# A hybrid decoder step on eight cores: key chunks ahead of the pool units, gate weights ahead of rows, constants in one transfer

## The edit

In PHASE1 two chunks of the third key pair (`Kc 2 0`, `Kc 2 1`) come ahead of all pool and query units. In PHASE2 and PHASE3 the gates, scores and maps stand in another order, and the lists of ScalarE and VectorE are written anew. Key units get a semaphore of their own for "high products done". Ten small constants come in one transfer, and the four rotary tables and the lambdas in another. The gate weights N1+1 and N1+2 are issued ahead of rows 2 to 4, and N1+3 and N1+4 ahead of rows 5 to 7; the shuffle of the queries comes just before the wait for the second chunk. GpSimd shuffles the keys of pair 0 before it makes `hf`, not after.

```diff
-PHASE1 = [("K", 0), ("sums",), ("Kc", 1, 0), ("rb", 0), ("rb", 1), ("Kc", 1, 1), ("rb", 2), ("Kc", 1, 2), ("u", 0),
-    ("Kc", 2, 0), ("u", 1), ("Kc", 2, 1), ("q", 0), ("u", 2), ("u", 3), ("q", 1), ("q", 2), ("q", 3), ("Kc", 2, 2),
-    ("Kc", 3, 0), ("q", 4), ("q", 5), ("q", 6), ("q", 7), ("Kc", 3, 1), ("Kc", 3, 2)]
-PHASE2 = [("S", 0), ("gate", 0), ("gate", 3), ("S", 1), ("gate", 1), ("T", 0), ("gate", 2), ("S", 2), ("gate", 4),
-    ("T", 1), ("gate", 5), ("V", 0), ("S", 3), ("AX", 0), ("V", 1), ("T", 2), ("O", 0), ("gate", 7), ("O", 1),
...
+PHASE1 = [("K", 0), ("sums",), ("Kc", 1, 0), ("rb", 0), ("rb", 1), ("Kc", 1, 1), ("rb", 2), ("Kc", 1, 2),
+    ("Kc", 2, 0), ("Kc", 2, 1), ("q", 0), ("u", 0), ("u", 1), ("u", 2), ("Kc", 2, 2), ("q", 1), ("q", 2), ("q", 3),
+    ("q", 4), ("u", 3), ("Kc", 3, 0), ("q", 5), ("q", 6), ("q", 7), ("Kc", 3, 1), ("Kc", 3, 2)]
+PHASE2 = [("S", 0), ("gate", 1), ("S", 1), ("gate", 3), ("gate", 0), ("S", 2), ("T", 0), ("gate", 2), ("S", 3),
+    ("gate", 4), ("T", 1), ("gate", 5), ("V", 0), ("AX", 0), ("V", 1), ("S", 4), ("T", 2), ("gate", 7), ("O", 0),
...
+HIGH_NO = [sum(not p and u[0][0] != "k" for p, u in zip(IS_PLAIN[:j + 1], UNITS)) for j in range(len(UNITS))]
...
-            return unit_done(j) if j < 2 else (s_hid, SPLIT_NO[j] - 1)
+            if UNITS[j][0][0] == "k":
+                return unit_done(j) if j < 2 else (s_khi, UNITS[j][1])
+            return s_hid, HIGH_NO[j]
...
-            sp.dma_start(g_mix[:], t_in["g_mix"]).then_inc(s_gmix, 16)
+            sp.dma_start(columns[:], t_in["c_columns"]).then_inc(s_cols, 16)
...
-            for name, t in (("c_cos", cos_k), ("c_sin", sin_k), ("c_cos_own", cos_o), ("c_sin_own", sin_o)):
-                sp.dma_start(t[:], t_in[name]).then_inc(s_tab, 16)
+            sp.dma_start(tables[:], t_in["c_tables"]).then_inc(s_tab, 16)
...
-            for name, t in (("g_mlp", g_mlp), ("g_final", g_fin), ("pool_scale", p_scale), ("g_subln", g_sub),
-                            ("c_iota", iota), ("c_half", half), ("c_csel", csel), ("c_map", cmap)):
-                sp.dma_start(t[:], t_in[name]).then_inc(s_cols, 16)
-            sp.dma_start(page_i[:], t_in["page_row"].to_broadcast([P, PAGES])).then_inc(s_cols, 16)
-            sp.dma_start(lam_in[:], t_in["lambdas"].to_broadcast([P, 4, HD])).then_inc(s_lam_in, 16)
...
             for kt in range(KT):
                 c = -(-(kt + 1) * D * 4 // (KT * CH * 4)) - 1
+                if kt == 2:
+                    shuffle_queries()
                 sp.wait_ge(s_k, NC * (PAIRS - 1) + c + 1)
+                if kt in (2, 5):
+                    load(N1 + (1, 3)[kt // 5])
+                    load(N1 + (2, 4)[kt // 5])
                 sp.dma_start(n_raw[:, kt], t_in["x_keys_n"][kt]).then_inc(s_xin[kt], 16)
-                if kt == 1:
-                    shuffle_queries()
-                if kt in (0, 2, 4, 6):
-                    load(N1 + kt // 2)
-            for j in range(N1 + 4, len(UNITS)):
+                if kt == 0:
+                    load(N1)
+            for j in range(N1 + 5, len(UNITS)):
                 load(j)
...
-                    mm.then_inc(s_hid, 2)
+                    mm.then_inc(s_khi, 1)
...
+            shuffle_keys(0)
             pool.wait_ge(s_hsc, 1)
-            pool.wait_ge(s_gmix, 16)
+            pool.wait_ge(s_cols, 16)
             pool.tensor_tensor(hf[:], x_own[:, :, 0:NT], g_mix[:].unsqueeze(2).to_broadcast([P, KT, NT]), ALU.mult).then_inc(s_hf, 1)
-            shuffle_keys(0)
             shuffle_keys(1)
```

More of the change, by code:

```diff
@@ L61 @@
 UNIT = KT * P
+COLUMNS = (("g_mix", KT), ("g_mlp", KT), ("g_final", KT), ("pool_scale", NG), ("g_subln", 1), ("iota", 1), ("half", 2),
+           ("csel", HEADS), ("map", 2), ("page", 4))
+COLUMN_AT = {name: sum(n for _, n in COLUMNS[:i]) for i, (name, _) in enumerate(COLUMNS)}
+N_COLUMNS = sum(n for _, n in COLUMNS)
+N_TABLES = 2 * NK + 2 * NT + 4 * HD
 GATES = 2 * KT
@@ L66 @@
 KEPT = (0, 1, 3)
-PHASE1 = [("K", 0), ("sums",), ("Kc", 1, 0), ("rb", 0), ("rb", 1), ("Kc", 1, 1), ("rb", 2), ("Kc", 1, 2), ("u", 0),
-    ("Kc", 2, 0), ("u", 1), ("Kc", 2, 1), ("q", 0), ("u", 2), ("u", 3), ("q", 1), ("q", 2), ("q", 3), ("Kc", 2, 2),
-    ("Kc", 3, 0), ("q", 4), ("q", 5), ("q", 6), ("q", 7), ("Kc", 3, 1), ("Kc", 3, 2)]
-PHASE2 = [("S", 0), ("gate", 0), ("gate", 3), ("S", 1), ("gate", 1), ("T", 0), ("gate", 2), ("S", 2), ("gate", 4),
[4 rows of a table removed]
-PHASE3 = [("gate", 11), ("scores",), ("osq", 1), ("weights",), ("gate", 10), ("grp",), ("gate", 12), ("gate", 15),
-    ("pool", 0), ("gate", 14), ("obc", 1), ("osum",), ("gate", 13), ("osq", 2), ("pool", 1), ("pool", 2),
+PHASE1 = [("K", 0), ("sums",), ("Kc", 1, 0), ("rb", 0), ("rb", 1), ("Kc", 1, 1), ("rb", 2), ("Kc", 1, 2),
+    ("Kc", 2, 0), ("Kc", 2, 1), ("q", 0), ("u", 0), ("u", 1), ("u", 2), ("Kc", 2, 2), ("q", 1), ("q", 2), ("q", 3),
+    ("q", 4), ("u", 3), ("Kc", 3, 0), ("q", 5), ("q", 6), ("q", 7), ("Kc", 3, 1), ("Kc", 3, 2)]
+PHASE2 = [("S", 0), ("gate", 1), ("S", 1), ("gate", 3), ("gate", 0), ("S", 2), ("T", 0), ("gate", 2), ("S", 3),
[4 rows of a table added]
+PHASE3 = [("gate", 11), ("scores",), ("osq", 1), ("gate", 14), ("grp",), ("weights",), ("gate", 10), ("gate", 12),
+    ("pool", 0), ("gate", 15), ("obc", 1), ("gate", 13), ("osum",), ("pool", 1), ("pool", 2), ("osq", 2),
     ("pool", 3), ("attn", 0), ("attn", 1), ("attn", 2), ("attn", 3), ("attn", 4), ("attn", 5), ("attn", 6),
@@ L283, in v_unit @@
     return UNIT_NO[("V", h)]
[L287 to L301, removed]
[3 rows of a table removed]
[L305 to L310, removed]
[3 rows of a table removed]
[L314 to L319, removed]
-    ("split", 101), ("split", 102), ("relu", 7), ("split", 103), ("split", 104), ("split", 105), ("split", 106),
[L321 to L326, removed]
@@ new lines @@
+ACT_ITEMS = [("xc", 0), ("first", 0), ("xc", 1), ("first", 1), ("xc", 2), ("x", 1), ("x", 2), ("split", 0),
+    ("split", 1), ("x", 3), ("x", 4), ("x", 5), ("x", 6), ("x", 7), ("hsum",), ("split", 2), ("split", 3),
+    ("kept", 0, 0), ("kept", 0, 1), ("split", 4), ("split", 5), ("kept", 0, 2), ("split", 6), ("split", 7),
+    ("kept", 1, 0), ("kout", 0), ("kept", 1, 1), ("kept", 1, 2), ("h", 0), ("h", 1), ("split", 8), ("split", 9),
+    ("kout", 1), ("q", 0), ("u", 0), ("split", 10), ("u", 1), ("split", 11), ("u", 2), ("split", 12),
+    ("split", 13), ("split", 14), ("q", 1), ("q", 2), ("kout", 2), ("q", 3), ("q", 4), ("split", 15),
+    ("split", 16), ("u", 3), ("split", 17), ("split", 18), ("split", 19), ("kept", 3, 0), ("q", 5), ("q", 6),
+    ("q", 7), ("kept", 3, 1), ("ksmp", 0), ("xn", 0), ("xn", 1), ("lambdas",), ("gate", 1), ("xn", 2),
+    ("kept", 3, 2), ("exp", 0), ("xn", 3), ("exp", 1), ("kout", 3), ("map", 0), ("gate", 3), ("xn", 4),
+    ("gate", 0), ("exp", 2), ("gate", 2), ("gate", 4), ("xn", 5), ("xn", 6), ("xn", 7), ("map", 1), ("gate", 5),
[9 rows of a table added]
+    ("split", 45), ("O", 6), ("O", 7), ("osq", 1), ("gate", 11), ("sexp",), ("grp", 0), ("gate", 14), ("grp", 1),
+    ("grp", 2), ("awc",), ("split", 49), ("split", 50), ("split", 51), ("grp", 3), ("gate", 10), ("gate", 12),
+    ("gate", 15), ("gate", 13), ("split", 52), ("split", 53), ("ohl", 0), ("osmp",), ("ohl", 1), ("split", 54),
+    ("sig", 1), ("split", 55), ("split", 56), ("split", 57), ("split", 58), ("attn", 0), ("split", 59),
+    ("split", 60), ("attn", 2), ("split", 61), ("mg", 0), ("split", 62), ("split", 63), ("attn", 4), ("attn", 6),
+    ("mg", 2), ("mg", 4), ("split", 64), ("split", 65), ("split", 66), ("mg", 6), ("split", 67), ("split", 68),
+    ("split", 69), ("wo", 0), ("wo", 2), ("split", 70), ("split", 71), ("wo", 4), ("x1", 0), ("x1", 1), ("x1", 2),
+    ("split", 72), ("split", 73), ("wo", 6), ("x1", 3), ("split", 74), ("x1", 4), ("x1", 5), ("x1", 6), ("x1", 7),
+    ("up", 0), ("up", 2), ("split", 75), ("relu", 0), ("split", 76), ("split", 77), ("split", 78), ("split", 79),
+    ("up", 4), ("split", 80), ("up", 6), ("split", 81), ("split", 82), ("up", 8), ("split", 83), ("split", 84),
+    ("split", 85), ("up", 10), ("relu", 1), ("up", 12), ("relu", 2), ("up", 14), ("split", 86), ("split", 87),
+    ("split", 88), ("up", 16), ("relu", 3), ("up", 18), ("split", 89), ("split", 90), ("split", 91), ("up", 20),
+    ("split", 92), ("split", 93), ("split", 94), ("relu", 4), ("up", 22), ("up", 24), ("split", 95), ("split", 96),
+    ("up", 26), ("split", 97), ("relu", 5), ("up", 28), ("split", 98), ("split", 99), ("split", 100), ("up", 30),
+    ("split", 101), ("relu", 6), ("relu", 7), ("split", 102), ("split", 103), ("split", 104), ("split", 105),
+    ("split", 106), ("split", 107), ("split", 108), ("split", 109), ("down", 0), ("split", 110), ("split", 111),
+    ("split", 112), ("split", 113), ("split", 114), ("split", 115), ("split", 116), ("down", 1), ("down", 2),
+    ("split", 117), ("split", 118), ("split", 119), ("split", 120), ("split", 121), ("split", 122), ("split", 123),
```

(100 more changed lines are left out.)

42 lines of the change are left out of this document (removed), and 24 rows, old and new, of tables (ACT_ITEMS, DVE_ITEMS, PHASE2).

## The computation

```python
h = _rms_norm(x, p['g_mix'], RMS_EPS)
z = h @ p['w_in']                      # [pool u | q | k | v | gates]
u = z[..., :OFF_Q]
q = _rope(z[..., OFF_Q:OFF_K].reshape(B, T, N_HEADS, 2, HEAD_DIM), pos)
k = _rope(z[..., OFF_K:OFF_V].reshape(B, T, N_HEADS, 2, HEAD_DIM), pos)
v = z[..., OFF_V:OFF_G].reshape(B, T, N_HEADS, 2 * HEAD_DIM)
gate_pool = jax.nn.sigmoid(z[..., OFF_G:OFF_G + D_MODEL])
gate_attn = jax.nn.sigmoid(z[..., OFF_G + D_MODEL:])
...
o = _rms_norm(o, p['g_subln'], SUBLN_EPS) * (1.0 - lam_init)
merged = (gate_pool * (pool_out @ p['w_pool_proj'])
          + gate_attn * (o.reshape(B, T, D_ATTN) @ p['w_attn_proj']))
x = x + merged @ p['w_o']
h2 = _rms_norm(x, p['g_mlp'], RMS_EPS)
x = x + jnp.square(jax.nn.relu(h2 @ p['w_up'])) @ p['w_down']
```

## The kernel as it stood

| what | before |
|---|---|
| median of 3 runs, us (lowest, highest) | 440.82 (440.65, 441.31) |
| profiled execution, us | 441.0 |
| its span, slowest core, us | 439.2 |
| spans of the 8 cores, us | 432.2 to 439.2 |
| TensorE busy, us (share of the span) | 404.2 (92%) |
| VectorE busy, us | 331.3 (75%) |
| ScalarE busy, us | 239.4 (55%) |
| DMA, mean over the span | 208 GB/s |

### One profiled run, no edit

The page is one execution under the profiler, slowest core; times in us unless marked ns, Lnnn a source line. Parts: engine busy times, 40 slices in busy tenths (PEclk is TensorE's granted clock), DMA queues, the critical chain, the costliest instruction groups (busy, mean ns, idle before and its releaser), DMA issues.

```text
span 439.2 us, 8675 instructions; the slowest of 8 cores (432.2 to 439.2 us)
## 1 busy us (share of the span) xinstructions
PE 404.2 (92%) x3454; PEld 367.5 (84%) x3454; DVE 331.3 (75%) x532; ACT 239.4 (55%) x419; POOL 60.8 (14%) x91
## 2 busy tenths in 40 slices
PE   1999989989989679999999999799898999999994
PEld 0889768978887458988979989799787999999993
DVE  1895389946967749565566577578989999999894
ACT  4864171244223536533547324356948979989831
POOL 0003020440300303580000220102003000000000
PEclk9998999999999969999999999789969999999997
DMA  5787704665395995509473153985999999999401
GB/s 160 251 273 251 225 31 144 157 156 198 74 238 156 282 317 170 207 1 286 169 196 143 19 222 103 302 312 150 282 331 315 331 335 314 323 323 338 179 1 49
DMA packets 30391, 91.28 MB, mean 208 GB/s; under 512 B 5200, under 2 KB 9168, under 8 KB 30224
## 3 DMA queue, kind: packets, MB, share of 16 engines
q1 hardware_dynamic: 26960, 79.89, 57.2%
q0 software_dynamic: 3392, 10.85, 8.3%
HBM read 83.81 MB, written 2.19 MB: 196 GB/s over the span
## 4 chain that ended last, share of the span: by engine, by line
PE 77%; DVE 10%; issue 4%; DMA 4%; SPq 3%; ACT 1%; DVEq 0%; ACTq 0%
PE ps L832 21%; PE ps L825 11%; PE ps L839 10%; PE ps L1053 7%; PE ps L888 5%; PE ps L889 5%; PE ps L895 4%; DMA x_own<-in_x_own_t 4%; PE ps L1050 4%; PE ps L1019 4%; DVE w_lo L1468 3%; SPq L758 2%; PE ps L1034 1%; DVE h_own L1506 1%; DVE prob L1665 1%
## 5 line engine op out<-in xcount | busy, mean ns | idle before, releaser
L1468 DVE TENSOR_TENSOR w_lo<-w_raw,w_hi 128x1024 bf16<-128x1024 f32 (+1 forms) x110 | 129.2, 1218 | 11.0 <-ACT w_hi L1222 10.7
L1222 ACT ACTIVATE w_hi<-w_raw 128x1024 fp32r<-128x1024 f32 (+1 forms) x110 | 108.8, 1043 | 25.3 <-issue 12.8
L888 PE MATMUL ps<-x_hi,w_hi 128*128 128x342 f32 x144 | 47.6, 335 | 0.1
L1053 PE MATMUL ps<-weightsT,n_hi 128*128 128x512 f32 (+7 forms) x256 | 46.9, 320 | 0.0
L889 PE MATMUL ps<-x_lo,w_hi 128*128 128x342 f32 x144 | 46.4, 326 | 0.0
L1053 PEld LDWEIGHTS ps<-weightsT,n_hi 128*128 128x128 f32 x256 | 41.9, 190 | 4.5 <-issue 2.0
L832 PE MATMUL ps<-x_hl,w_hi 128*128 128x260 f32 x256 | 35.4, 289 | 1.4 <-DVE x_hl L1506 1.3
L825 PE MATMUL ps<-hf,w_raw 128*128 128x130 f32 x224 | 29.5, 288 | 6.9 <-issue 6.8
L825 PEld LDWEIGHTS ps<-hf,w_raw 128*128 128x128 f32 x224 | 27.7, 201 | 9.6 <-issue 9.6
L832 PE MATMUL ps<-ff_hl,w_hi 128*128 128x260 f32 x256 | 34.5, 287 | 0.0
L832 PEld LDWEIGHTS ps<-x_hl,w_hi 128*128 128x128 f32 x256 | 31.8, 188 | 2.0 <-DVE x_hl L1506 1.7
(11 more groups left out here) (243 smaller groups left out, 737.8 us busy)
## 6 DMA issues: line engine op xcount, KB each, us to landing
w_raw<-in_w_units SPq DMA_DIRECT2D x126, 512.0 KB, 12.3
k_raw<-k_rot POOLq DMA_DIRECT2D x32, 128.2 KB, 6.2
n_raw<-in_x_keys_n SPq DMA_DIRECT2D x8, 512.0 KB, 11.0
x_raw<-in_x_keys_t SPq DMA_DIRECT2D x7, 513.0 KB, 12.8
x_own<-in_x_own_t SPq DMA_DIRECT2D x1, 1032.0 KB, 17.2
w_raw<-in_w_first SPq DMA_DIRECT2D x4, 256.0 KB, 7.6
out_u_t<-u_all POOLq DMA_DIRECT2D x1, 576.0 KB, 8.8
out_k_t<-k_own POOLq DMA_DIRECT2D x4, 130.0 KB, 4.1
```

What stands on the lines that cost most here:

```text
L888: pe.matmul(out, hi_[:, w], x_hi[:, c, kt], start=kt == 0, stop=False)
L1053: mm = pe.matmul(out[:, :, RUN * kt:], n_hi[:, kt, d], at_hl[:, :, a0:a1], start=kt == 0, stop=False)
L1222: act.activation(w_hi[HI[j]][:, part], w_raw[RAW[j]][:, part], ACT.Copy).then_inc(s_whi, 1)
L1468: dve.tensor_tensor(w_lo[RAW[j]][:, part], w_raw[RAW[j]][:, part], w_hi[HI[j]][:, part].bitcast(F32), ALU.subtract).then_inc(s_wlo, 1)
```

## Timing with the edit

New time over old: 0.9869, so faster.

The kernel after took 435.62 us in the median (434.09 to 436.57), beside 441.06 us for the kernel before on the same chip: ratio 0.9869, 95% interval 0.983 to 0.9907. The forecast was 435.8 us. In a few executions one die or both run longer at a lower clock; the ratios and intervals leave these out, the medians do not.

What follows compares the result with a forecast made beforehand. The prediction took TensorE, busy for 92% of the span, to set the end, so only its idle and slow-clock stretches could be won. 1.6 + 3.4 = 5.0 us off 440.8 gave 435.8 us, range 430.5 to 440.5.

Steps and rivals of the forecast that it cites:

- 1.6 us for one wait: First own-row unit on TensorE: its wait for the scaled rows goes with two key chunks in front, 1.6 us.
- 3.4 us for gate weights: Plain gate units on TensorE: weights issued earlier land 3.7 to 5.5 us sooner; 3.4 of 6.8 us of waits booked.
- The own counter of keys touches no wait of TensorE: Key units' separate counter: claimed to touch no TensorE wait that the forecaster could see; nothing booked.
- the place of hf touches no wait: Where GpSimd makes hf: claimed to touch no TensorE wait that the forecaster could see; nothing booked.
- The two unexplained waits: Gates 1 and 2 on TensorE, 2.06 and 4.75 us without shown releaser: read as weights not landed, queued behind rows.
- the clock, which I had named and not booked: Granted clock of 0.90 in the stretch of the gate waits: may give back some 2 us more, not booked.
- The risk named: From 305 us on, VectorE's rewritten lists stall TensorE on weights' low parts some 7 us more; end near 443 us.
- The constants in fewer transfers touch no wait: Constants loaded in fewer transfers: claimed to touch no TensorE wait that the forecaster could see; nothing booked.

## Looking back

### Why the forecast came out right in size, and which of its steps were wrong

The forecast was 435.8 us, 5.0 us less than before: 1.6 us for one wait and 3.4 us for gate weights. Measured were 435.62 us. The largest part of the gain is another: the first phase between the row factors and the first scores is 6.4 us shorter (83.2 to 76.8 us in the mean of the cores), and a little over half of that is that the key units no longer share a counter with the others. With that counter alone put into the kernel before, this stretch falls by 3.4 us on every core and the time is 436.74 us, ratio 0.9911. The whole is a sum of seven parts, in means of the cores. The five gains of 12.7 us are the counter (3.4), the place of `hf` (1.6), the order of the first phase (1.4), the stretch before the first `AX` product (2.5) and the one behind the last (3.8). The two losses of 6.4 us are the start (3.8) and the stretch of the `AX` products (2.6). The forecast had two of the gains, one through key chunks that were not needed for it and one through a wait whose end was worth little by itself. That the sum came within 0.2 us of the measured time is luck.

- "The own counter of keys touches no wait of TensorE." Wrong: it is worth 3.4 us. The profile had five waits of 3.3 us in all ahead of own-row products, with releaser "issue", and I did not ask what they were. The one counter was awaited by a unit's place in the list of units, but a key pair adds its share only at its third chunk; until then every split of a query or pool weight into a used block waited for a later unit's products, then ran 1.06 us while TensorE stood.
- "With two key chunks in front the wait of 1.6 us goes." The wait went, and the chunks would cover it, but they were not needed for it. In the kernel after, the last scaled rows are written at 82.4 us and TensorE comes to them at 84.4, behind the two chunks. With the old orders of the first phase, and the rest of the change in place, the wait is gone as well: VectorE's writes of `h_own` had been held up by GpSimd's `hf` (one of 2023 ns among seven of about 343), and `hf` now comes after them. So "the place of hf touches no wait" was wrong too, as far as these durations show it; `hf` was not moved alone. The key chunks and the lists around them are worth 1.4 us in this stretch.
- "The gate weights ahead of the rows give 3.4 us." The two unexplained waits were late weights, as I read them: in the trace of the kernel before the weights land at 149.12 and 156.76 us and their products start at 149.21 and 156.86. But their end is not worth 3.4 us, and the place of the transfers does not bring it. The stretch from the first scores to the first `AX` gained 2.5 us, and with the gate weights back between the rows the kernel takes 434.37 us and the stretch 27.9 us, both as after; only one core of eight then shows 3.8 us of such waits. What is left of the change there is the new order of gates and scores on TensorE, which was not run alone. The step that failed is taking the end of a wait as time won. New short waits come in its place, for `prob_first`, the gates' bank, the first value unit's weight and the scores' `nbias` (1.3, 1.2, 0.8 and 0.6 us). Most of the 2.5 us goes with the clock, which I had named and not booked: the lower level lasted 4.3 us in the mean of the cores in this stretch, then 0.9. Two cores of the kernel before had none of it and took 28.2 and 29.0 us in spite of 5.3 and 6.1 us of late weights; the six of the kernel after that had none took 27.9 in the mean, only some 0.7 us less.
- The risk named, that the rewritten lists stall TensorE from 305 us on, turned out the other way. The stretch behind the last `AX` is 3.8 us shorter, and with the third phase's old orders alone put back it is 72.2 in place of 69.4 us and the time 438.96. The single waits changed little (6.5 us before, 5.6 after on the slowest cores); but the granted clock from 305 to 343 us is 0.99 in place of 0.91. In the mean the lower level lasted 4.3 in place of 10.7 us of this stretch. At half rate that would be 3.2 of the 3.8 us, an estimate that the single cores bear out only in part: of those with 3.4 us of the lower level, the one with the old orders took 71.1 us and those with the new ones 68.9. How the gain divides between the clock and the order stays open.
- "The constants in fewer transfers touch no wait." Nothing speaks against it: with them, and the item of the next point moved back, the row factors come at 55.1 us (55.0 before).
- Two losses were not foreseen. At the start the low part of the last x_keys tile stood in VectorE's list behind sums that wait for `x_own`: row factors at 58.8 in place of 55.0 us. With that one item moved back the kernel takes 430.65 us, ratio 0.977. And between the `AX` products ScalarE's new list splits a gate weight early that is asked for only after GpSimd's windows: up to 6 us on a core, 2.6 in the mean. With the windows ahead of the page gathers the stretch is 95.8 us again. In the kernel before the windows ended as late beside the first `AX` product (24.8 to 26.6 us behind it; 23.8 to 26.5 after) and nothing waited; there the split stood later in ScalarE's list.

The risk I named was in the right kind, rewritten lists, but in the wrong place. What stays open: `hf` by itself, the new order of gates and scores by itself, and the early split by itself, none of which was run alone.

### What to carry to other kernels

Before you book a large diff by its headline, ask of each "issue" wait on the engine that sets the end which semaphore it was: a counter that is waited for by list order but raised by another order makes waits that no row names. A wait that goes is not time won until you know what TensorE waits for next. A wait for a late transfer in an in-order list holds all that stands behind it, so put what the bounding engine needs ahead of it; the same goes for a transfer queue. And compare the time between milestones on all cores, not the totals: here 12.7 us were gained and 6.4 lost again for 6.3 net (6.5 measured), and each loss went with one moved item or call (the two were not run together).
